# Retention projections of a two-layer network: three rounded products a term replaced by one plain fp32 product, weights in 2 MB chunks

## The chip, the cores and the metric

One core of one Trainium2 chip runs the whole network in one launch. The metric is the device time in microseconds (us), lower is better. Times are those of whole executions; the profile is of one more execution.

## The reference, cut to what matters

Two layers, each a mixer and a mixture of experts, on 256 tokens of width 1024, all in fp32. The mixer of layer 1 is a retention with 8 heads:

```python
p = h @ w_in                                  # 1024 x 6144
q, k, v, g = split(p)                         # 1024, 1024, 2048, 2048
q, k = rope(q), rope(k) * DK ** -0.5
o = head_group_norm(chunkwise_retention(q, k, v), gn_g)
y = silu(g) * o
return y @ w_out                              # 2048 x 1024
```

Ahead of every sublayer `shift, scale, gate = adaln(c, w, b)`, a vector times a 1024 x 3072 matrix (adaLN), then `h = x * (1 + scale) + shift`; behind it `layer_norm(alpha * x + (1 + gate) * y)`. The experts take the tokens with 32 sets of gate, up and down weights (3 MB each set, read once in each layer).

## The kernel before, in words

Five engines run programs of their own, coupled by semaphores; the order on each is written out by hand. Two arenas in SBUF, W (24576 words a partition) and M (16384), are shared out by slices. SP issues all loads, in one order, and waits on its own queue for the place of a load to be free. The order of the network on TensorE: the mixer of layer 0 (convolutions and attention, with the output projection at L1170), `experts(0)`, `turn_x(2)` (L910: x transposed, then copied out as hT with shift and scale by VectorE at L1378 and ScalarE at L675), the retention, `turn_x(3)`, `router(1)`, `experts(1)`.

**Experts.** Per layer 8 quads of 4 experts, 6 chunks of 2 MB each, in a ring of 7 places: six places of 4096 words in W (place j is W[4096 j:4096 (j+1)]) and one in M. `load_chunk` (L494) reloads a place when its chunk was used. Chunk n of a layer takes the place that `PLACE_ORDER` names for n % 7. At a layer's end VectorE closes the sum with L1525, L1528 and the statistics L1383, for each quarter of the output.

**Retention projections.** `w_in` comes as 12 column chunks of 512 (q, k: 0 to 3, v: 4 to 7, gate: 8 to 11), each in two parts of 1 MB (k steps 0 to 3 and 4 to 7), `w_out` in 8 parts. For each part ScalarE rounds the weights to fp32r (`split_hi`, L813), VectorE subtracts (`split_lo`, L1310; the first two are GpSimd's), and TensorE forms three products for each of 4 k steps and 2 halves of the tokens:

```python
pe.matmul(PS[:, n % 4, :], h_hi[:, tok], hi[:, k, :], start=(kk == 0), stop=False)      # L1233
pe.matmul(PS[:, n % 4, :], h_hi[:, tok], lo[:, k, :], start=False, stop=False)          # L1234
ins = pe.matmul(PS[:, n % 4, :], h_lo[:, tok], hi[:, k, :], start=False, stop=(kk == KD - 1))
```

Four PSUM banks take turns (n = 2c + t); ScalarE copies them out (L850, L852, L854) and TensorE waits for the copy of four banks before. The output product (L1289 to L1291) does the same with y, turned by TensorE (`turn_y`, L1270) and rounded. hT itself is split in `h_hi` (L667) and `h_lo` (L1743). The output projection of layer 0 (L1170) has always been plain:

```python
for t in range(TT):                     # 2
    for h in range(2):
        for k in range(KD):             # 8
            ins = pe.matmul(PS[:, 2 * t + h, :], yT0[:, k, P * t:P * (t + 1)],
                            w_out0[k][:, HALF * h:HALF * (h + 1)], start=(k == 0), stop=(k == KD - 1))
```

**Between the chunks** stand, on TensorE: behind chunk 3 `turn_heads(0)` (L1195, waits for GpSimd's `ret_rope(0)`, which starts when chunk 1 is copied out; the copy of chunk 2 waits for it too), behind 4 third 8, behind 5 `turn_heads(1)`, behind 7 third 9, behind 7 to 10 two scores each (L1204, L1205) and behind 8 to 11 two heads each (L1214 to L1216). VectorE multiplies the scores by the decay, takes the statistics of a pair of heads (`pair_var`) and normalizes and gates it (`pair_norm`); ScalarE takes the root between (`pair_rstd`).

**adaLN.** A third is 8 blocks of 512 KB, each added by VectorE (L1345, L1348), two buffers from block 64 on; then TensorE sums over the partitions (`third`, L894, or L898 and L899 for a gate) and VectorE finishes it (L1356 to L1370). `LATE_AT` says how many of the 32 late blocks (thirds 8 to 11) go with each chunk. Thirds 10 and 11 are taken behind the output product. GpSimd also multiplies x by the gain of the last layer norm (L1864, L1865).

## Time and profile before

| what | value |
|---|---|
| median of 3 runs | 986.6 us (985.62 to 987.69) |
| profiled execution, its own time | 984.61 us |
| its span, first to last instruction | 982.7 us |
| mean granted TensorE clock | 0.884 |
| TensorE (PE) busy | 739.0 us, 75% |
| its weight loads (PEld) | 474.8 us, 48% |
| VectorE (DVE) / ScalarE (ACT) / GpSimd (POOL) | 452.7 / 233.7 / 138.3 us |
| HBM read | 305.87 MB, 312 GB/s over the span |

Busy time is a share of the whole span, and the stages differ: a row is to be read with its stretch. Matmuls overlap, so the pitch of their starts tells their cost, and not their duration. "f32" in a row is the width of the elements, for fp32r too.

### The profile page before, as it was taken

How to read it: one execution, taken by the hardware profiler on the slowest of the kernel's cores; microseconds unless marked ns; L12 is line 12 of the kernel's file. 1: busy time of each engine (PE TensorE's matmuls, PEld its weight loads, DVE VectorE, ACT ScalarE, POOL GpSimd, SP SyncE). 2: the span in 40 equal slices, each digit the busy share in tenths (PEclk: the TensorE clock that was granted, in tenths of full speed). 3: DMA queues.
4: the chain of work that ended last, by engine and by line, in shares of the span. 5: the costliest groups of instructions: out<-in, count | busy, mean ns of one | idle time of the engine just before them, and what ended most of it. 6: DMA issues, size and time to landing. Idle time of an engine off the chain costs nothing.

```text
span 982.7 us, 12274 instructions
## 1 busy us (share of the span) xinstructions
PE 739.0 (75%) x5176; PEld 474.8 (48%) x5176; DVE 452.7 (46%) x732; ACT 233.7 (24%) x415; POOL 138.3 (14%) x69
## 2 busy tenths in 40 slices
PE   2599899929776667663897999989938776677853
PEld 2477584625333233321676788868616333233320
DVE  4657765880221012117685975885681220122116
ACT  0025240123111011102433334554033111011101
POOL 0000130060000000016477500000050000000003
PEclk9999788869898898986897999999768988888787
DMA  8989577986999999996484786766535999999992
GB/s 287 363 317 328 166 244 245 346 338 266 408 409 409 409 409 408 409 407 238 152 315 147 264 306 229 267 237 267 217 124 226 409 408 408 409 408 409 408 408 101
DMA packets 93794, 307.74 MB, mean 313 GB/s; under 512 B 10629, under 2 KB 11686, under 8 KB 93610
## 3 DMA queue, kind: packets, MB, share of 16 engines
q1 hardware_dynamic: 93738, 306.94, 81.6%
q8 instruction: 42, 0.69, 0.3%
q14 instruction: 14, 0.11, 0.0%
HBM read 305.87 MB, written 1.05 MB: 312 GB/s over the span
## 4 chain that ended last, share of the span: by engine, by line
DMA 41%; PE 39%; DVE 10%; ACT 3%; SPq 3%; POOL 2%; issue 2%; DVEq 0%; ACTq 0%; POOLq 0%
DMA W<-in_moe_w_up 18%; DMA W<-in_moe_w_gate 10%; DMA M<-in_moe_w_up 5%; DMA W<-in_moe_w_down 5%; PE PS L981 4%; PE PS L1233 4%; PE PS L1234 4%; PE PS L1235 4%; PE PS L1170 3%; PE PS L894 3%; DMA M<-in_ada_mix_w 2%; PE PS L1067 2%; PE PS L1289 2%; PE PS L1291 1%; PE PS L1290 1%
## 5 line engine op out<-in xcount | busy, mean ns | idle before, releaser
L981 PE MATMUL PS<-W,M 128*32 128x256 f32 x1792 | 137.9, 464 | 105.3 <-DMA W<-in_moe_w_gate 52.9
L1536 DVE TENSOR_TENSOR M<-M,PS 128x256 f32<-128x256 f32 x16 | 9.7, 608 | 324.5 <-ACT M L711 324.5
L981 PEld LDWEIGHTS PS<-W,M 128*32 128x32 f32 x1792 | 65.7, 129 | 179.8 <-DMA W<-in_moe_w_up 63.5
L1233 PE MATMUL PS<-w_hi,h_hi 128*128 128x512 f32 x192 | 78.2, 407 | 7.1 <-DVE h_lo L1743 3.7
L1310 DVE TENSOR_TENSOR w_lo<-W,w_hi 128x2048 fp32r<-128x2048 f32 x25 | 63.5, 2539 | 37.8 <-ACT w_hi L813 37.7
L1234 PE MATMUL PS<-w_lo,h_hi 128*128 128x512 f32 x192 | 77.0, 401 | 0.0
L1235 PE MATMUL PS<-w_hi,h_lo 128*128 128x512 f32 x192 | 76.8, 400 | 0.0
L813 ACT ACTIVATE w_hi<-W 128x2048 fp32r<-128x2048 f32 x27 | 51.6, 1915 | 93.8 <-PE PS L1235 93.0
L1881 POOL TENSOR_TENSOR M<-M,gates 128x512 f32<-128x512 f32 x8 | 10.2, 1276 | 438.4 <-DVE M L1515 438.4
L1348 DVE SCALAR_TENSOR_TENSOR M<-M,c_silu 128x1024 f32<-128x1024 f32 x49 | 62.9, 1283 | 19.2 <-DMA M<-in_ada_mix_w 14.6
L711 ACT ACTIVATE M<-PS 128x256 f32<-128x256 f32 x16 | 6.1, 383 | 265.2 <-PE PS L981 265.2
L959 PE MATMUL PS<-M 128*128 128x512 f32 x128 | 62.1, 605 | 2.7 <-DVE M L1525 2.3
L947 PE MATMUL PS<-M 128*128 128x128 bf16 x768 | 49.6, 229 | 12.2 <-DVE M L1504 12.2
L947 PEld LDWEIGHTS PS<-M 128*128 128x128 bf16 x768 | 46.8, 103 | 20.2 <-DVE M L1504 12.5
L704 ACT ACTIVATE M<-PS,mod_c 128x128 f32<-128x128 f32 x128 | 46.5, 467 | 40.1 <-PE PS L947 40.1
L1008 PE MATMUL PS<-W,M 128*32 128x512 f32 x448 | 51.8, 596 | 3.7 <-DMA W<-in_moe_w_down 2.0
L1067 PE MATMUL PS<-hT,W 128*128 128x256 f32 x192 | 47.7, 399 | 0.0
L1864 POOL TENSOR_TENSOR x<-x,ln_g 128x1024 f32<-128x1024 f32 x6 | 15.1, 2512 | 231.1 <-DVE M L1429 167.5
L1233 PEld LDWEIGHTS PS<-w_hi,h_hi 128*128 128x128 f32 x192 | 37.7, 196 | 17.0 <-issue 4.8
L1348 DVE SCALAR_TENSOR_TENSOR hT<-W,c_silu,hT 128x1024 f32<-128x1024 f32 x28 | 44.7, 1595 | 2.5 <-DMA W<-in_ada_ffn_w 1.3
L1234 PEld LDWEIGHTS PS<-w_lo,h_hi 128*128 128x128 f32 x192 | 37.6, 196 | 7.6
L1235 PEld LDWEIGHTS PS<-w_hi,h_lo 128*128 128x128 f32 x192 | 37.3, 194 | 8.1
(270 smaller groups left out, 1114.4 us busy)
## 6 DMA issues: line engine op xcount, KB each, us to landing
W<-in_moe_w_gate SPq DMA_DIRECT2D x28, 2048.0 KB, 23.6
W<-in_moe_w_up SPq DMA_DIRECT2D x28, 2048.0 KB, 23.7
W<-in_moe_w_down SPq DMA_DIRECT2D x28, 2048.0 KB, 23.7
W<-in_ret_w_in SPq DMA_DIRECT2D x24, 1024.0 KB, 6.6
M<-in_ada_mix_w SPq DMA_DIRECT2D x40, 512.0 KB, 5.2
M<-in_ada_ffn_w SPq DMA_DIRECT2D x24, 512.0 KB, 4.9
W<-in_ada_ffn_w SPq DMA_DIRECT2D x24, 512.0 KB, 4.4
M<-in_moe_w_gate SPq DMA_DIRECT2D x4, 2048.0 KB, 24.2
```

The lines of the kernel that those rows point to most:

```text
L704: ins = act.activation(xselT[:, k, :], PS[:, GATH[g], P * (k % 4):P * (k % 4) + P], ACT.Identity, bias=mod_c[:, 2 * l + 1, 0, k:k + 1], sc ...
L813: act.activation(w_hi[n % 2][:, :], raw, ACT.Copy).then_inc(w_hi_ready, 1)
L947: ins = pe.matmul(o, x_parts[j][:, t, k, :], sel[b][:, t].rearrange("p e s -> p (e s)"), start=(t + j == 0), stop=(t + j == TT + 1))
L959: pe.matmul(PS[:, SCAT[t], :], turn[b][:, 2 * P + P * t:2 * P + P * (t + 1)], y_sb[:, HALF * h:HALF * (h + 1)], start=True, stop=True).the ...
L981: ins = pe.matmul(PS[SLOTS * e:SLOTS * (e + 1), GU, FE * u:FE * (u + 1)], xselT[:, k, SLOTS * e:SLOTS * (e + 1)], w[:, e, FE * kk:FE * (kk ...
L1008: ins = pe.matmul(PS[SLOTS * e:SLOTS * (e + 1), DOWN[h], :], turn[b][:, P * k + SLOTS * e:P * k + SLOTS * (e + 1)], w[:, e, HALF * h:HALF ...
L1067: ins = pe.matmul(PS[:, bank, 256 * half:256 * half + 256], w_conv[j][:, k, P * c:P * (c + 1)], hT[:, k, :], start=(k == 0), stop=(k == KD ...
L1233: pe.matmul(PS[:, n % 4, :], h_hi[:, tok], hi[:, k, :], start=(kk == 0), stop=False)
L1234: pe.matmul(PS[:, n % 4, :], h_hi[:, tok], lo[:, k, :], start=False, stop=False)
L1235: ins = pe.matmul(PS[:, n % 4, :], h_lo[:, tok], hi[:, k, :], start=False, stop=(kk == KD - 1))
L1310: eng.tensor_tensor(w_lo[n % 2][:, :], part_raw(n)[0], w_hi[n % 2][:, :].bitcast(F32), ALU.subtract)\
L1348: dve.scalar_tensor_tensor(acc, ada_buf(n), c_silu[:, k:k + 1], acc, ALU.mult, ALU.add).then_inc(ada_used, 1)
```

## The change

The rounded parts go. The projections take whole chunks of 2 MB (8 k steps x 512 columns of `w_in`, 4 k steps x 1024 of `w_out`, 4 of these) in places 3, 4 and 1 of the ring in turn, and hT and y as they are. A chunk's reload waits on SP's queue until the chunk is used, behind four adaLN blocks for each of chunks 0 to 7 and none after. The late adaLN buffers and sums move to place 5. Expert chunk 0 of layer 1 is loaded ahead of the late blocks, the next six at new points. Scores stand behind chunks 6 to 9 and heads behind 7 to 10; `pair_rstd` goes ahead of a chunk's copies; thirds 10 and 11 go into chunks 10 and 11. y is turned and copied by ScalarE and VectorE in turn, with its gain, and the first four turnings precede the output product.

```diff
-RET_PARTS = 2 * RET_CHUNKS
-OUT_PARTS = RV // P // 2
-RAW_PARTS = RET_PARTS + 3
+OUT_CHUNKS = 4
+OUT_K = RV // P // OUT_CHUNKS
+RET_PLACES = (3, 4, 1)
...
-LATE_AT = (3, 3, 2, 3, 3, 3, 3, 3, 3, 3, 2, 1)
+LATE_AT = (4, 4, 4, 4, 4, 4, 4, 4, 0, 0, 0, 0)
...
-PLACE_ORDER = ((3, 4, 0, 1, 2, 5, 6), (3, 4, 5, 0, 1, 2, 6))
+PLACE_ORDER = ((3, 4, 0, 1, 2, 5, 6), (0, 5, 2, 6, 4, 1, 3))
...
-            at = 10240 + D * (n % RING) if n < LATE else 22528 + D * (n % 2)
+            at = 10240 + D * (n % RING) if n < LATE else 20480 + D * (n % 2)
...
-            return M[:, 14336 + D * (m % 2):14336 + D * (m % 2 + 1)] if m < LATE_M else hflat[:, D * (m % 2):D * (m % 2 + 1)]
+            at = (14336 if m < LATE_M else 22528) + D * (m % 2)
+            return (M if m < LATE_M else W)[:, at:at + D]
...
-        mixed = {0: hflat[:, 0:D], 2: M[:, 12288:12288 + D]}
-        w_raw = [W[:, 12288 + 2048 * j:14336 + 2048 * j] for j in range(3)]
-        w_raw_out = [M[:, 2048 * j:2048 * (j + 1)] for j in range(4)]
...
-        w_hi = [rounded(f"w_hi{j}", "W", 4096 * j, 2048) for j in range(2)]
-        w_lo = [rounded(f"w_lo{j}", "W", 4096 * j + 2048, 2048) for j in range(2)]
-        h_hi = rounded("h_hi", "W", 18432, 2048)
-        h_lo = rounded("h_lo", "W", 20480, 2048)
+        gated_y = hflat[:, 0:D]
+
+        def ret_chunk(n):
+
+            ring = n % len(RET_PLACES)
+            at = 4096 * RET_PLACES[ring]
+            k = KD if n < RET_CHUNKS else OUT_K
+            return W[:, at:at + 4096].rearrange("p (k n) -> p k n", k=k), ret_ld[ring], 16 * (n // len(RET_PLACES) + 1)
...
-        yT_hi = rounded("yT_hi", "M", 8192, 4096)
-        yT_lo = rounded("yT_lo", "W", 8192, 4096)
+        yT1 = M[:, 8192:12288].rearrange("p (k t) -> p k t", k=RV // P)
...
+            def load_ret(n):
+
+                dst, ld, _ = ret_chunk(n)
+                src = w_in[:, :, HALF * n:HALF * (n + 1)] if n < RET_CHUNKS else \
+                    w_o1[:, OUT_K * (n - RET_CHUNKS):OUT_K * (n - RET_CHUNKS + 1), :]
+                sp.dma_start(dst, src).then_inc(ld, 16)
...
+            for n, place_used in ((0, 5), (1, 4), (2, 2)):
+                sp.wait_ge(chunk_used, LAYER_CHUNKS - place_used)
+                load_ret(n)
             load_ln(1)
             dense_loads(0)
             load_router(1)
             sp.wait_ge(chunk_used, LAYER_CHUNKS)
             sp.dma_start(W[:, 8192:10240], a["decay"]).then_inc(decay_ld, 16)
+            load_chunk(1, 0)
             late = LATE
             for c in range(RET_CHUNKS):
-                for j in range(LATE_AT[c]):
-                    if j < 2:
-                        load_part(2 * c + 3 + j)
-                    if late == LATE:
-                        sp.wait_ge(h_lo_ready, 2)
+                for _ in range(LATE_AT[c]):
                     load_ada(late)
                     late += 1
-                if LATE_AT[c] < 2:
-                    load_part(2 * c + 4)
+                sp.wait_ge(ret_ps, 2 * (c + 1))
+                load_ret(c + 3)
             assert late == BLOCKS
             load_ln(2)
-            sp.wait_ge(w_lo_ready, RET_PARTS + 2)
-            load_chunk(1, 0)
-            sp.wait_ge(w_lo_ready, RAW_PARTS)
-            sp.wait_ge(ret_ps, 2 * RET_CHUNKS)
+            sp.wait_ge(third_ps, THIRDS)
             load_chunk(1, 1)
-            load_part(RAW_PARTS + 4)
-            sp.wait_ge(ada_used, BLOCKS)
+            sp.wait_ge(ret_y, RH // 2)
             load_chunk(1, 2)
+            sp.wait_ge(out_used, 1)
+            load_ret(RET_CHUNKS + 3)
+            sp.wait_ge(ryT_ps, RH)
+            load_chunk(1, 3)
+            sp.wait_ge(out_used, 2)
+            load_chunk(1, 4)
+            sp.wait_ge(out_used, 3)
+            load_chunk(1, 5)
             sp.wait_ge(y_ps, 8)
-            for n in (3, 4, 5):
-                load_chunk(1, n)
-            sp.wait_ge(x_ready, 6)
             for n in range(6, LAYER_CHUNKS):
                 load_chunk(1, n)
...
-            split_hi(0)
-            split_hi(1)
...
             for c in range(RET_CHUNKS):
-                split_hi(2 * c + 2)
-                split_hi(2 * c + 3)
+                if c >= 8:
+                    pair_rstd(c - 8)
...
-                if c >= 8:
-                    head_out(2 * (c - 8))
-                    head_out(2 * (c - 8) + 1)
-                if c >= 9:
-                    pair_rstd(c - 9)
+                if 7 <= c < 11:
+                    head_out(2 * (c - 7))
+                    head_out(2 * (c - 7) + 1)
...
                 act.wait_ge(ryT_ps, n + 1)
                 for k in (2 * n, 2 * n + 1):
-                    act.activation(yT_hi[:, SEQ * k:SEQ * (k + 1)], PS[:, 4 + n % 4, 256 * (k % 2):256 * (k % 2) + 256], ACT.Copy,
-                                   scale=gn_g[:, k:k + 1]).then_inc(ryT_hi, 1)
-
...
+                    ins = act.activation(yT1[:, k, :], PS[:, 4 + n % 4, 256 * (k % 2):256 * (k % 2) + 256], ACT.Copy,
+                                         scale=gn_g[:, k:k + 1])
+                ins.then_inc(ryT_act, 1)
+
+            for n in range(0, RH, 2):
+                turned_y(n)
...
+            h_ready(2)
             for c in range(RET_CHUNKS):
-                for part in range(2):
-                    m = 2 * c + part
-                    pe.wait_ge(w_lo_ready, m + 1)
-                    pe.wait_ge(h_lo_ready, part + 1)
-                    hi = w_hi[m % 2][:, :].rearrange("p (k n) -> p k n", k=4)
-                    lo = w_lo[m % 2][:, :].rearrange("p (k n) -> p k n", k=4)
-                    for t in range(TT):
-                        n = 2 * c + t
-                        if n >= 4 and part == 0:
-                            pe.wait_ge(ret_sb, n - 3)
-                        for k in range(4):
-                            kk = 4 * part + k
-                            tok = slice(SEQ * kk + P * t, SEQ * kk + P * (t + 1))
-                            pe.matmul(PS[:, n % 4, :], h_hi[:, tok], hi[:, k, :], start=(kk == 0), stop=False)
-                            pe.matmul(PS[:, n % 4, :], h_hi[:, tok], lo[:, k, :], start=False, stop=False)
-                            ins = pe.matmul(PS[:, n % 4, :], h_lo[:, tok], hi[:, k, :], start=False, stop=(kk == KD - 1))
-                        if part == 1:
-                            ins.then_inc(ret_ps, 1)
-                    if part == 0:
-                        ins.then_inc(part_used, 1)
+                w, ld, loaded = ret_chunk(c)
+                pe.wait_ge(ld, loaded)
+                for t in range(TT):
+                    n = 2 * c + t
+                    if n >= 4:
+                        pe.wait_ge(ret_sb, n - 3)
+                    for k in range(KD):
+                        ins = pe.matmul(PS[:, n % 4, :], hT[:, k, P * t:P * (t + 1)], w[:, k, :],
+                                        start=(k == 0), stop=(k == KD - 1))
+                    ins.then_inc(ret_ps, 1)
+                    if t == 0 and c == 10:
+                        pe.wait_ge(decayed, RH)
+                        third(10, 4)
+                    if t == 0 and c == 11:
+                        pe.wait_ge(third_ready, 11)
+                        third(11, 4)
                 if c == 3:
                     turn_heads(0)
                 if c == 4:
@@ -1244,71 +1173,62 @@
                     third(8, 4)
                 if c == 5:
                     turn_heads(1)
-                if c == 7:
+                if c == 6:
                     pe.wait_ge(retT_ready, 8)
                     third(9, 6)
-                if c == 8:
+                    ret_scores(0)
+                    ret_scores(1)
+                if c == 7:
                     pe.wait_ge(third_ready, 10)
-                    pe.wait_ge(ret_sb, 16)
-                if c >= 8:
-                    ret_head(2 * (c - 8))
-                    ret_head(2 * (c - 8) + 1)
                 if 7 <= c < 11:
-                    ret_scores(2 * (c - 7))
-                    ret_scores(2 * (c - 7) + 1)
-            pe.wait_ge(decayed, RH)
+                    p = c - 7
+                    pe.wait_ge(ret_sb, 2 * (4 + p + 1))
+                    ret_head(2 * p)
+                    ret_head(2 * p + 1)
+                    if p < 3:
+                        ret_scores(2 * p + 2)
+                        ret_scores(2 * p + 3)
+            pe.wait_ge(third_ready, THIRDS)
             pe.wait_ge(rhead_sb, 2 * RH)
             def turn_y(n):
                 pe.wait_ge(ret_y, n // 2 + 1)
                 if n >= 4:
-                    pe.wait_ge(ryT_lo, 2 * (n - 3))
+                    pe.wait_ge(ryT_dve if n % 2 else ryT_act, (n - 4) // 2 + 1)
                 for k in (2 * n, 2 * n + 1):
                     for t in range(TT):
                         at = 256 * (k % 2) + P * t
                         ins = pe.transpose(PS[:, 4 + n % 4, at:at + P], o1[:, t, P * k:P * (k + 1)], ident)
                 ins.then_inc(ryT_ps, 1)
-            for n in range(3):
+            for n in range(4):
                 turn_y(n)
             pe.wait_ge(ret_sb, 2 * RET_CHUNKS)
-            for j in range(OUT_PARTS):
-                m = RET_PARTS + j
-                pe.wait_ge(w_lo_ready, m + 1)
-                pe.wait_ge(ryT_lo, 2 * (j + 1))
-                hi = w_hi[m % 2][:, :].rearrange("p (k n) -> p k n", k=2)
-                lo = w_lo[m % 2][:, :].rearrange("p (k n) -> p k n", k=2)
+            for j in range(OUT_CHUNKS):
+                w, ld, loaded = ret_chunk(RET_CHUNKS + j)
+                pe.wait_ge(ld, loaded)
+                pe.wait_ge(ryT_act, j + 1)
+                pe.wait_ge(ryT_dve, j + 1)
                 for t in range(TT):
                     for h in range(2):
-                        cut = slice(HALF * h, HALF * (h + 1))
-                        for k in range(2):
-                            kk = 2 * j + k
-                            tok = slice(SEQ * kk + P * t, SEQ * kk + P * (t + 1))
-                            pe.matmul(PS[:, 2 * t + h, :], yT_hi[:, tok], hi[:, k, cut], start=(kk == 0), stop=False)
-                            pe.matmul(PS[:, 2 * t + h, :], yT_hi[:, tok], lo[:, k, cut], start=False, stop=False)
-                            ins = pe.matmul(PS[:, 2 * t + h, :], yT_lo[:, tok], hi[:, k, cut], start=False, stop=(kk == RV // P - 1))
-                        if j == OUT_PARTS - 1:
+                        for k in range(OUT_K):
+                            kk = OUT_K * j + k
+                            ins = pe.matmul(PS[:, 2 * t + h, :], yT1[:, kk, P * t:P * (t + 1)],
+                                            w[:, k, HALF * h:HALF * (h + 1)], start=(kk == 0), stop=(kk == RV // P - 1))
+                        if j == OUT_CHUNKS - 1:
                             ins.then_inc(y_ps, 1)
-                if j < OUT_PARTS - 1:
-                    ins.then_inc(part_used, 1)
-                if j + 3 < RH:
-                    turn_y(j + 3)
-            pe.wait_ge(ryT_lo, RV // P)
-            third(10, 4)
...
+                if j < OUT_CHUNKS - 1:
+                    ins.then_inc(out_used, 1)
+                if j < 2:
+                    turn_y(2 * j + 4)
+                    turn_y(2 * j + 5)
...
-        def split_lo(eng, n):
-
-            eng.wait_ge(w_hi_ready, n + 1)
-            eng.tensor_tensor(w_lo[n % 2][:, :], part_raw(n)[0], w_hi[n % 2][:, :].bitcast(F32), ALU.subtract)\
-               .then_inc(w_lo_ready, 1)
...
-                dve.wait_ge(ryT_hi, 2 * n + 2)
+                dve.wait_ge(ryT_ps, n + 1)
                 for k in (2 * n, 2 * n + 1):
-                    dve.scalar_tensor_tensor(yT_lo[:, SEQ * k:SEQ * (k + 1)], PS[:, 4 + n % 4, 256 * (k % 2):256 * (k % 2) + 256],
+                    ins = dve.tensor_scalar(yT1[:, k, :], PS[:, 4 + n % 4, 256 * (k % 2):256 * (k % 2) + 256],
+                                            gn_g[:, k:k + 1], None, ALU.mult)
+                ins.then_inc(ryT_dve, 1)
...
             late = LATE
             for c in range(RET_CHUNKS):
-                split_lo(dve, 2 * c + 2)
-                if c >= 9:
-                    pair_var(c - 9)
-                ada_sum(late)
-                split_lo(dve, 2 * c + 3)
-                if c == RET_CHUNKS - 1:
-                    turned_y(0)
-                    turned_y(1)
-                if c >= 9:
-                    pair_norm(c - 9)
...
-                if c == 7:
+                if c == 6:
                     third(9, 6)
...
-                if 7 <= c < 11:
-                    decayed_scores(2 * (c - 7))
-                    decayed_scores(2 * (c - 7) + 1)
-                for n in range(1, LATE_AT[c]):
-                    ada_sum(late + n)
-                late += LATE_AT[c]
-            pair_var(RH // 2 - 1)
+                if 6 <= c < 10:
+                    decayed_scores(2 * (c - 6))
+                    decayed_scores(2 * (c - 6) + 1)
+                if c >= 9:
+                    pair_norm(c - 9)
+                if c >= 8:
+                    pair_var(c - 8)
+                if c >= 10:
+                    third(c, 4)
+                for _ in range(LATE_AT[c]):
+                    ada_sum(late)
+                    late += 1
+            turned_y(1)
+            turned_y(3)
             pair_norm(RH // 2 - 1)
-            turned_y(2)
-            for n in range(3, RH + 1):
-                split_lo(dve, RET_PARTS + n - 1)
-                if n < RH:
-                    turned_y(n)
+            turned_y(5)
+            turned_y(7)
             residual(2, 0)
             variance(2, 0)
             residual(2, 1)
@@ -1842,8 +1748,6 @@
             normal(2, 1)
-            third(10, 4)
...
@@ -1902,8 +1806,6 @@
             x_with_gain(0)
             residual_ahead(0)
-            split_lo(pool, 0)
-            split_lo(pool, 1)
             x_with_gain(1)
```

## Rows read from the trace of the kernel before

**Rows 1.** The page: GB/s in 40 slices; one costly group (busy, mean ns).

```profile
...
GB/s 287 363 317 328 166 244 245 346 338 266 408 409 409 409 409 408 409 407 238 152 315 147 264 306 229 267 237 267 217 124 226 409 408 408 409 408 409 408 408 101
...
L1348 DVE SCALAR_TENSOR_TENSOR hT<-W,c_silu,hT 128x1024 f32<-128x1024 f32 x28 | 44.7, 1595 | 2.5 <-DMA W<-in_ada_ffn_w 1.3
...
```

**Rows 2.** The windows: us, busy (x records) of each engine, PEclk, DMA share, GB/s.

```profile
...
170.30:184.20 13.90, 13.90 (x34) 6.37 (x34) 13.13 (x18) 0.20 (x1) 0.00 (x0) 1.00 0.73 245
471.50:697.40 225.90, 213.76 (x937) 175.12 (x938) 162.43 (x176) 87.98 (x96) 58.36 (x27) 0.96 0.64 238
585.00:590.00 5.00, 5.00 (x17) 4.07 (x16) 3.69 (x7) 0.00 (x0) 0.00 (x0) 0.67 0.77 264
...
```

**Rows 3.** The chain of waits: start us, us, what.

```profile
...
446.55 0.70 DVE M L1525
...
449.61 4.80 DVE M L1528
...
461.38 0.71 DVE stats L1383
...
697.54 3.58 PE PS L894 x16
...
964.71 0.70 DVE M L1525
...
972.60 0.70 DVE stats L1383
...
```

**Rows 4.** The instructions of line L1233: ns min/median/max, first and last start.

```profile
...
L1233 PE MATMUL PS<-w_hi,h_hi x192: 389/389/793, 471.5 to 641.7; 128*128 128x512 f32 x192
...
```

**Rows 5.** Timeline of TensorE, rounded products and third 8: start us, us.

```profile
...
540.63 0.39 PE L1234 MATMUL PS<-w_lo,h_hi 128*128 128x512 f32 x1
...
541.76 1.02 PE L898 MATMUL PS<-hT,cst 128*128 128x512 f32 x2
...
```

**Rows 6.** The instructions of line L1170, the output projection of layer 0.

```profile
...
L1170 PE MATMUL PS<-M x32: 592/592/1199, 149.7 to 183.6; 128*128 128x512 f32 x32
...
L1170 PE MATMUL PS<-W,M x32: 592/592/593, 154.9 to 182.7; 128*128 128x512 f32 x32
...
```

**Rows 7.** Timeline of TensorE, second half of that projection and its successor.

```profile
...
170.19 2.84 PE L1170 MATMUL PS<-M 128*128 128x512 f32 x6
...
184.03 0.64 PE L894 MATMUL PS<-cst,M 128*128 128x1 f32 x3
```

**Rows 8.** Timeline of TensorE: heads turned, third 9, heads and scores, x turned.

```profile
...
556.88 1.91 PE L1195 MATMUL PS<-cst,M 128*128 128x128 f32 x16
...
580.43 3.74 PE L894 MATMUL PS<-cst,hT 128*128 128x1 f32 x16
...
597.96 0.59 PE L1214 MATMUL PS<-M,W 128*128 128x256 f32 x2
...
601.78 0.48 PE L1233 MATMUL PS<-w_hi,h_hi 128*128 128x512 f32 x1
...
708.97 3.67 PE L910 MATMUL PS<-cst,x 128*128 128x128 f32 x16
...
```

**Rows 9.** Line L1195, turned heads: what its engine waited for (us, times).

```profile
...
  POOL M L1324: 8.3, 2
...
```

**Rows 10.** Timeline of GpSimd, first and last operation of the first rotation.

```profile
...
498.09 2.92 POOL L1318 TENSOR_TENSOR W<-M,trig_r 128x512 f32<-128x512 f32 x1 [18.70 <-ACT M L850]
...
521.53 1.26 POOL L1324 TENSOR_TENSOR M<-W 128x512 f32<-128x512 f32 x1
```

**Rows 11.** Timeline of ScalarE at the start of the retention.

```profile
...
469.13 1.00 ACT L675 ACTIVATE hT<-PS,mod_c 128x256 f32<-128x256 f32 x2
...
```

**Rows 12.** Timeline of VectorE, last residual and normalization of the retention.

```profile
...
700.35 0.67 DVE L1393 TENSOR_TENSOR M<-PS,gates 128x512 f32<-128x512 f32 x1
...
703.97 0.81 DVE L1411 TENSOR_SCALAR x<-x,mv,rstd 128x1024 f32<-128x1024 f32 x1 [0.27 <-ACT rstd L684]
...
```

**Rows 13.** The page's DMA issues: KB each, median us to landing.

```profile
...
W<-in_ada_ffn_w SPq DMA_DIRECT2D x24, 512.0 KB, 4.4
...
```

89 lines of the change are left out of this document (8 added, 81 removed).

## The prediction

> **What bounds the kernel now.** I read the page first, for the traffic: the two expert stages move 408 to 409 GB/s for slice after slice, and the stretch between them about half of that [rows 1]. So the expert stages wait for their weights and nothing in this change makes those fewer; what can move is the time from the last expert weights of layer 0 (about 446 us) to the first expert product of layer 1. Of that, the windows show 471.5 to 697.4 us, the retention products: TensorE is busy 213.8 of 225.9 us, idle only 12.1, at a mean clock of 0.96, while the DMA moves 238 GB/s [rows 2]. TensorE is the bound there, so a change is worth what it does to TensorE's own work, plus the 12.1 us of waits, plus what it takes from the two ends of the stretch.
>
> The ends are read from the chain of waits [rows 3]. Ahead of the stretch, VectorE's closing sums of layer 0 run from 446.55 to the last statistics at 461.38, 14.8 us. The same code at the end of layer 1 runs from 964.71 to 972.60, 7.9 us. The difference sits in additions at L1528, one of which takes 4.8 us in layer 0 [rows 3], while GpSimd runs the first two subtractions of `split_lo`. Behind the stretch, thirds 10 and 11 stand on TensorE from 697.5 [rows 3], and the turning of x is queued behind them.
>
> **The change part by part.** *The products.* A term of the retention was three rounded matmuls of 128x512; it is one plain fp32 matmul now. The old count is one record each: 12 chunks x 2 parts x 2 x 4 = 192 terms and 192 records at L1233 [rows 4]. Five records start in 541.76 - 540.63 = 1.13 us, so 0.226 us each and 0.68 us a term [rows 5]. The new kind is in the trace already, the output projection of layer 0, which the code writes as 2 x 2 x 8 = 32 matmuls of the same shape. It has 64 records [rows 6]: a plain matmul is two records. The second half, 16 matmuls, starts at 170.19 and its successor at 184.03, at full clock [rows 2, 7]: 13.84 / 16 = 0.865 us a term. Reading one record as one matmul would halve the price and turn the sign, so this is the step on which all depends. There are 192 terms in the projections and 64 in the output product, 256 in all: before 768 x 0.226 = 173.6 us, after 256 x 0.865 = 221.4 us. The arithmetic on TensorE grows by 47.8 us.
>
> *What else stands on TensorE in the stretch*, at full-clock rows [rows 5, 8]: two turnings of heads of 16 transposes, at most 1.9 us by its row and 1.7 to the next start, 3.3; the 32 transposes of y, the same kind, 3.3; third 8 and, newly inside, third 11, four pairs of records about 1.05 us apart, 4.1 each, 8.2; third 9 and, newly inside, third 10, 3.7 by the row and 3.6 to the next start, 7.2; four times two heads with two scores, 597.96 to 601.78, 3.8 each, 15.3. Half clock: the stretch began cold before too, and I keep 2.1 us. Behind third 9 the window from 585 shows a granted clock of 0.67 [rows 2], some 3.4 us at 1.2 GHz, worth 1.7 us; third 10 is the same work, so 3.4 for both. Hand-overs 0.5. Sum 221.4 + 3.3 + 3.3 + 8.2 + 7.2 + 15.3 + 2.1 + 3.4 + 0.5 = 264.7 us, if nothing waits. The same terms for the kernel before give 173.6 + 29.6 + 12.1 idle, and up to 9 for the clock (0.96 of full over 225.9 us is 18 us at half): 224 against 225.9 measured. So the stretch grows by 38.8 us.
>
> *Waits that go.* All 12.1 us are given back above; 8.3 of them stand ahead of the turning of heads, which waited for GpSimd's rotation [rows 9]. `ret_rope(0)` on GpSimd starts when chunk 1 is copied out. The rotation took 24.8 us, 498.09 to 522.8 [rows 10], against two chunks of 10.9. Two chunks are now 27.7 us, and VectorE, without the subtractions, disturbs GpSimd less. The cover is those two chunks; its margin is 3 us in the worst case and about 7 if GpSimd is slowed only by the adaLN sums.
>
> *The start.* Without `split_lo` on GpSimd the closing sums need 7.9 us as in layer 1, 6.9 less. ScalarE's second pair of hT copies starts at 469.13 only because a rounding copy of 1.06 us stands ahead, and the first product waited for `h_lo` until 471.5 [rows 4, 11]; without them hT is ready at 469.1. Together the stretch starts at 462.2 instead of 471.5: 9.3 us gained.
>
> *The end.* The thirds are gone from here. VectorE's residual also follows closer, since each of the four last accumulations takes 3.5 us (four terms), more than VectorE's three operations of about 0.7 on a half: behind the last product only L1393 at 700.35 to the normalization at 703.97 + 0.81 stay, 4.4 us [rows 12], then the second half of the turning, 1.8 (half of 3.67 [rows 8]). Before, the turning started at 708.97, and 15.3 us lay between the last product (697.4) and its end (712.6); now 6.4. 8.9 us gained.
>
> *Loads.* A 1 MB part becomes a 2 MB chunk in three places, and each chunk's reload stands on SP's queue behind four adaLN blocks in two buffers, which wait for VectorE's sums. One block lands in 4.4 us [rows 13], a sum takes 1.6 [rows 1]: two buffers turn in 6.0, four blocks in 12.0, against 13.8 of a chunk. The queue may be slower than that for some chunks; a reload has the two chunks behind it as cover, 27 us. The reload of chunk 3 is the tightest. From 443 us on the queue holds three chunks, the gains, decay (its place unchanged), the expert chunk that now comes forward and two blocks, 11 MB, 28 us at 409 GB/s: 471. Two more blocks wait for VectorE, to about 476, and the reload lands near 485; it is needed at 506. From chunk 3 on VectorE waits for TensorE's heads and scores ahead of its sums; both have over 10 us in hand. In chunks 8 to 10 ScalarE stands in `pair_rstd` ahead of the copies out; about 13 us behind the chunk's end they are done, and TensorE needs the bank at 18. Expert chunks 1 to 6 load during the output product and land before the routing ends, as before. The 32 roundings and 32 subtractions that go lay beside TensorE's products (ScalarE is busy 88 of 225.9 us there, VectorE 162 [rows 2]) and are costed at nothing beyond the waits above. Scores and heads stand one product chunk earlier; they cost TensorE the same, and their cover is the same products.
>
> **Sum.** +38.8 - 9.3 - 8.9 = +20.6 us on the profiled execution's own 984.6: 1005.2. The median of the runs stands 2.0 above that execution; I say 1006.
>
> **The rivals.** *Cheap products.* TensorE would be spaced by its weight loads, which are busy 6.4 of 13.9 us in the plain stretch and 175 of 225.9 in the old one [rows 2]: loads fall from 768 to 512 records. If a term cost only its two loads (6.37 / 34 = 0.19 us each, 0.38), the stretch would lose 124 us and the kernel would end near 881, faster. The point is whether a second record may start within 0.4 us of the first; 32 records in 13.84 us say no, and I give it 0.03.
> The Trainium skill ("TensorE: Matmul & The Clock Gate", Back-to-back issue gap) has a sustained spacing of about 131 ns for matmuls of 512 columns in a real stream; an estimate by that page, with two such matmuls for each plain record (0.43 us against 0.226), is 256 x 4 x 0.131 = 134 us for the products, which would make the change faster. The trace disagrees: 0.226 us is the closest spacing of its 512-column records.
> *The rope wait comes back.* GpSimd, slowed by adaLN sums and by its own late start, needs over 27.7 us; TensorE stands behind chunk 3, cools, and copies of chunk 2 wait too. At the old size this is 8.3 us [rows 9] and 2 of clock: 1016. Chance 0.06.
> *A late chunk.* The block-by-block queue turns slower than 13.8 us, say 16.5 with a 2 MB load inside each turn; over eight turns 22 us, less 14 or more of cover, so up to 8: 1013. 0.05.
> *No change*: some 20 us more of hidden waits in the old stretch than I see. The terms leave 2 us unexplained, so 0.02.
> A bound on my own sum: all half-clock terms absent and cooler work behind, 5.5 and 2 us less; 998. Above, the rope case.
>
> **Numbers.** The forecast itself has 0.84. The range 998 to 1016 leaves out the cheap products, no change and the tail of the waits. About 0.2% is what a measurement of this kernel tells from no change. Faster takes the cheap products and a remainder, 0.04; same 0.02; slower 0.94.
>
> **What would show it.** Right: plain terms of two records at 0.43 us, 512 records for 256 terms; a first product near 462; the closing additions (now L1528) all near 0.7 to 1 us; no idle over 1 us behind chunk 3 (index from 0); last output product near 727; no thirds between it and the turning of x; expert stages unchanged. Wrong: one record a term, a gap before the heads are turned, TensorE waiting for a load of `ret_w_in`, or a clock below 0.9 within the chunks.

## The result, and the profile after

The changed kernel is slower: 1002.59 us in the median of 4 runs (996.34 to 1008.14) against 987.14 us of the kernel before beside it (985.62 to 988.02), a ratio of 1.0197 with a 95% interval of 1.014 to 1.0253. The two medians by themselves stand 1.0157 apart, inside that interval: that the kernel is slower is clear, whether by more than 2% is not. Its profiled execution took 997.64 us, its span is 995.9 us, 13.2 more than before.

From the page of the changed kernel, the traffic in 40 slices and three costly groups (busy, mean ns of one, idle before and its releaser):

```profile
GB/s 295 359 299 336 212 251 233 400 214 385 409 408 409 410 409 408 409 399 300 288 235 281 203 253 145 144 145 284 212 79 173 408 409 408 409 409 409 409 409 105
...
L1160 PE MATMUL PS<-W,hT 128*128 128x512 f32 x384 | 169.2, 599 | 1.2 <-DVE hT L1298 1.2
...
L1268 DVE SCALAR_TENSOR_TENSOR W<-W,c_silu 128x1024 f32<-128x1024 f32 x28 | 41.5, 1483 | 31.5 <-DMA W<-in_ada_ffn_w 18.4
...
L1218 PE MATMUL PS<-W,M 128*128 128x512 f32 x128 | 55.5, 593 | 0.2 <-DVE M L1711 0.2
```

The expert stages read at 408 to 410 GB/s as in [rows 1]; between them the kernel now moves less, down to 144 in the projections. The two lines of products have 384 + 128 = 512 records for the 256 terms, and TensorE's whole idle time ahead of them is 1.4 us.

The windows of the changed kernel (us, busy of PE, PEld, DVE, ACT, POOL with records, granted clock, DMA share, GB/s): the whole stretch, its first 13.4 us, and 6 us that hold most of third 9 and what follows it.

```profile
457.60:719.70 262.10, 261.90 (x704) 129.66 (x704) 86.70 (x149) 33.49 (x61) 46.65 (x28) 0.99 0.62 225
...
457.60:471.00 13.40, 13.38 (x27) 5.88 (x28) 0.75 (x1) 0.60 (x1) 9.34 (x4) 0.87 0.81 317
...
564.00:570.00 6.00, 6.00 (x22) 5.47 (x23) 1.04 (x4) 0.10 (x1) 0.00 (x0) 0.75 0.22 88
```

Against [rows 2] every engine but TensorE does less (VectorE 86.7 for 162.4 us, ScalarE 33.5 for 88.0, weight loads 129.7 for 175.1), the waits fall from 12.1 to 0.2 us, the clock rises from 0.96 to 0.99, and the stretch is 36.2 us longer all the same. An engine that was never idle for long got more to do; what the others were relieved of is worth only the waits.

The timeline of TensorE in the changed kernel (start us, us, line, records, idle before):

```profile
457.62 56.94 PE L1160 MATMUL PS<-W,hT 128*128 128x512 f32 x128 [1.22 <-DVE hT L1298]
514.39 1.91 PE L1127 MATMUL PS<-cst,M 128*128 128x128 f32 x16
516.14 13.90 PE L1160 MATMUL PS<-W,hT 128*128 128x512 f32 x32
529.88 1.02 PE L830 MATMUL PS<-W,cst 128*128 128x512 f32 x2
...
563.31 3.73 PE L826 MATMUL PS<-cst,W 128*128 128x1 f32 x16
...
629.73 3.73 PE L826 MATMUL PS<-cst,W 128*128 128x1 f32 x16
633.32 7.11 PE L1160 MATMUL PS<-W,hT 128*128 128x512 f32 x16
...
662.90 13.97 PE L1218 MATMUL PS<-W,M 128*128 128x512 f32 x32 [0.19 <-DVE M L1711]
...
692.20 27.63 PE L1218 MATMUL PS<-W,M 128*128 128x512 f32 x64
722.78 1.16 PE L842 MATMUL PS<-cst,x 128*128 128x128 f32 x8 [2.95 <-DVE x L1330]
...
757.53 5.39 PE L913 MATMUL PS<-W,M 128*32 128x256 f32 x96 [1.60 <-ACT M L659]
```

A chunk of 16 terms is 32 records in 529.88 - 516.14 = 13.74 us, 0.86 a term and 0.43 a record. The first four chunks come without a break, and the heads are turned right behind them (no wait ahead of 514.39). Behind third 10 (629.73) the half chunk takes 7.11 us, where the one ahead of it takes 7.03 (from 622.86).

The two ends in the chain of waits of the changed kernel (start us, us, what):

```profile
442.02 0.70 DVE M L1444
...
449.18 0.70 DVE M L1447
...
449.90 0.70 DVE stats L1303
...
457.62 1.19 PE PS L1160
```

The closing sums of layer 0 now take 7.9 us to the last statistics, as those of layer 1 did in [rows 3], and the products start 15.6 us behind the first closing addition instead of 471.5 - 446.55 = 25.0. Behind the last product (719.7) the experts start at 757.53, after 37.8 us, where before it was 744.27 - 697.4 = 46.9. The first expert product in the timeline of TensorE of the kernel before:

```profile
744.27 7.11 PE L981 MATMUL PS<-W,M 128*32 128x256 f32 x128 [1.59 <-ACT M L704]
```

So the stages between the two profiles add up to -9.4 + 36.2 - 9.0 = +17.8 us. The spans differ by 13.2, since in this execution the part ahead of the change ran 4.5 us shorter (442.02 against 446.55); the experiments return to that. The expert stage of layer 1 takes 238.4 us in both.

### The profile page after: what moved, and what is told of

The parts are those of the page before. It is cut to its first block, busy times and chain, and to the rows that moved or that the text cites. A ratio compares the mean times of both kernels' runs of the same rounds, so it can differ in the third digit from the quotient of the medians.

```text
span 995.9 us, 11615 instructions
## 1 busy us (share of the span) xinstructions
PE 772.1 (78%) x4920; PEld 421.8 (42%) x4920; DVE 363.4 (36%) x692; ACT 173.3 (17%) x375; POOL 113.7 (11%) x67
## 4 chain that ended last, share of the span: by engine, by line
PE 46%; DMA 40%; DVE 9%; SPq 2%; issue 2%; ACT 1%; DVEq 0%
DMA W<-in_moe_w_up 20%; PE PS L1160 17%; DMA W<-in_moe_w_gate 10%; PE PS L1218 6%; DMA W<-in_moe_w_down 5%; PE PS L913 4%; PE PS L1102 3%; PE PS L999 3%; PE PS L826 3%; DMA M<-in_moe_w_up 2%; DMA M<-in_ada_mix_w 1%; PE PS L991 1%; SPq L476 1%; PE PS L879 1%; DVE M L1268 1%
## 5 line engine op out<-in xcount | busy, mean ns | idle before, releaser
L913 PE MATMUL PS<-W,M 128*32 128x256 f32 x1760 | 135.6, 465 | 102.3 <-DMA W<-in_moe_w_up 50.0
L1160 PE MATMUL PS<-W,hT 128*128 128x512 f32 x384 | 169.2, 599 | 1.2 <-DVE hT L1298 1.2
L1160 PEld LDWEIGHTS PS<-W,hT 128*128 128x128 f32 x384 | 73.1, 193 | 91.1 <-issue 89.5
L891 PE MATMUL PS<-M 128*128 128x512 f32 x128 | 62.1, 605 | 2.7 <-DVE M L1444 2.3
L1218 PE MATMUL PS<-W,M 128*128 128x512 f32 x128 | 55.5, 593 | 0.2 <-DVE M L1711 0.2
L1268 DVE SCALAR_TENSOR_TENSOR W<-W,c_silu 128x1024 f32<-128x1024 f32 x28 | 41.5, 1483 | 31.5 <-DMA W<-in_ada_ffn_w 18.4
L999 PEld LDWEIGHTS PS<-hT,W 128*128 128x128 f32 x192 | 38.2, 203 | 5.8 <-issue 0.3
L913 PE MATMUL PS<-M 128*32 128x256 f32 x288 | 23.7, 485 | 18.0 <-DMA M<-in_moe_w_up 9.5
L1434 DVE TENSOR_TENSOR M<-M,PS 128x512 f32<-128x512 f32 x48 | 33.0, 687 | 11.2 <-PE PS L891 11.2
L1218 PEld LDWEIGHTS PS<-W,M 128*128 128x128 f32 x128 | 24.1, 190 | 29.6 <-issue 29.6
L891 PEld LDWEIGHTS PS<-M 128*128 128x128 f32 x128 | 21.3, 189 | 33.4 <-issue 20.8
```

What stands on the lines that cost most here:

```text
L891: pe.matmul(PS[:, SCAT[t], :], turn[b][:, 2 * P + P * t:2 * P + P * (t + 1)], y_sb[:, HALF * h:HALF * (h + 1)], start=True, stop=True).the ...
L913: ins = pe.matmul(PS[SLOTS * e:SLOTS * (e + 1), GU, FE * u:FE * (u + 1)], xselT[:, k, SLOTS * e:SLOTS * (e + 1)], w[:, e, FE * kk:FE * (kk ...
L999: ins = pe.matmul(PS[:, bank, 256 * half:256 * half + 256], w_conv[j][:, k, P * c:P * (c + 1)], hT[:, k, :], start=(k == 0), stop=(k == KD ...
L1160: ins = pe.matmul(PS[:, n % 4, :], hT[:, k, P * t:P * (t + 1)], w[:, k, :], start=(k == 0), stop=(k == KD - 1))
L1218: ins = pe.matmul(PS[:, 2 * t + h, :], yT1[:, kk, P * t:P * (t + 1)], w[:, k, HALF * h:HALF * (h + 1)], start=(kk == 0), stop=(kk == RV // ...
L1268: dve.scalar_tensor_tensor(acc, ada_buf(n), c_silu[:, k:k + 1], acc, ALU.mult, ALU.add).then_inc(ada_used, 1)
```

## The experiments

They ran in three groups; the kernel before measured 982.17 us beside the first four, 980.53 beside the next four and 986.28 beside the last. Ratios are to those.

**1. The changed kernel again** (no edit), to size the spread of one profile.

> The changed kernel once more, unaltered. Its four runs gave 996 to 998 and 1007 to 1008, while those of the kernel before lay within 2.4 us. Theory: the retention stretch is the same in every run (262 us, TensorE without waits) and the spread comes from elsewhere; the ratio is again about 1.02 and the profile shows a stretch of 261 to 265 us. Rival: the wait for the rotated heads or a late 2 MB chunk comes back in some runs, 8 to 10 us; then a profile of a run near 1008 shows a gap of TensorE inside the retention.

Measured: 996.02 us (994.66 to 997.07, 6 runs), ratio 1.0125 (1.0099 to 1.015); span 995.1, first product at 457.0, experts from 756.77. The stages repeat to within 1 us. The median of the runs is 6.6 us below that of the first chip, and the ratio is below the 1.02 that was expected. The profile is of an execution of 996.9 us, so it can't say what those near 1008 held; experiment 8 looks again.

**2. One k step of the projections left out**: the price of a term, and whether anything stands close behind TensorE. The output lacks the eighth k step of each projection.

```diff
-                    for k in range(KD):
+                    for k in range(KD - 1):
```

> The changed kernel without the last of 8 k steps in each projection chunk (24 of 192 terms left out). Theory, TensorE sets the stretch at 0.865 us a term: 24 x 0.865 = 20.8 us less than the changed kernel. Rival, a term costs its two weight loads (0.38): 9 us less. Rival, the loads of chunks set the stretch: 0 to 5 us less.

Measured: 982.95 us (974.67 to 986.98, 10 runs), ratio 0.9989 (0.9961 to 1.0017). TensorE is still never idle, as the window of the projections shows:

```profile
461.20:647.00 185.80, 185.80 (x496) 94.08 (x497) 72.32 (x123) 28.06 (x50) 46.21 (x28) 0.96 0.66 232
```

From the first product to the first turning of y they take 647.08 - 461.19 = 185.9 us, in the changed kernel 660.81 - 457.62 = 203.2, so 17.3 us went. 24 terms at 0.865 are 20.8 us. The other 3.5 are in two rows of the timeline of TensorE, where pieces follow a third:

```profile
512.75 12.18 PE L1160 MATMUL PS<-W,hT 128*128 128x512 f32 x28
...
528.88 13.98 PE L1160 MATMUL PS<-W,hT 128*128 128x512 f32 x28
...
610.87 6.17 PE L1160 MATMUL PS<-W,hT 128*128 128x512 f32 x14
...
620.47 7.95 PE L1160 MATMUL PS<-W,hT 128*128 128x512 f32 x14
```

The same 28 records take 12.18 or 13.98 us, the same 14 records 6.17 or 7.95: 1.8 us each, part of it at the lower granted clock (0.96 over the window against 0.98 in experiment 1). The price of a term holds, and here the clock took back a sixth of what fewer terms gave. The rival of 0.38 us a term, 9 us in all, falls. The median fell by less than the stretch, by 13.1 us against experiment 1: in this profile the first product starts at 461.19, 4.2 us later than there, ahead of anything that the edit touches.

**3. Thirds 10 and 11 back behind the output product** (and the load of expert chunk 1 behind them), all else as changed.

```diff
-                    if t == 0 and c == 10:
-                        pe.wait_ge(decayed, RH)
-                        third(10, 4)
-                    if t == 0 and c == 11:
-                        pe.wait_ge(third_ready, 11)
-                        third(11, 4)
...
+            third(10, 4)
+            third(11, 6)
...
             turn_x(3)
```

> The changed kernel with thirds 10 and 11 taken behind the output product again, and expert chunk 1 loaded behind them. Theory: the stretch loses 3.6 + 4.1 = 7.7 us (9.4 with the half clock behind third 10), the end gains what stands between the last product and the turned x, 11.6 + 3.7 instead of 6.4, 8.9 us: the sum is within 2 us of the changed kernel. Rival: moving them was a gain of its own, the kernel is 5 to 9 us slower than the changed one.

Measured: 999.6 us (995.64 to 1003.56, 4 runs), ratio 1.015 (1.0108 to 1.0191). The timeline of TensorE:

```profile
690.71 27.63 PE L1212 MATMUL PS<-W,M 128*128 128x512 f32 x64
...
763.42 5.39 PE L913 MATMUL PS<-W,M 128*32 128x256 f32 x96 [1.60 <-ACT M L659]
```

The stretch from the first product (463.9) to the last one's end is 254.4 us, 7.7 shorter than in the changed kernel; from there to the experts it is 45.1, 7.3 longer. With a start that was 1.5 us longer in this execution that makes 329.9 us between the last expert product of layer 0 (433.52) and the first of layer 1, against 328.8. By the profile, moving the two thirds shifts some 7.5 us from the end into the middle and is no gain of its own: most of the 8.9 us at the end and of what thirds 10 and 11 add to the stretch are one thing. The median is 3.6 us above that of experiment 1, more than the 2 us expected, but the intervals of the two ratios overlap, and two of the four runs lie near 996.

**4. The kernel before without GpSimd's subtractions**: VectorE takes both, ahead of and behind its copies of hT.

```diff
+            split_lo(dve, 0)
             h_banks(2)
...
+            split_lo(dve, 1)
             dve.wait_ge(h_lo_ready, 2)
...
-            split_lo(pool, 0)
-            split_lo(pool, 1)
```

> The kernel before, with the first two subtractions given to VectorE, one ahead of the copies of hT and one behind the two halves of h_lo, and none on GpSimd. Theory: the closing additions of layer 0 take 7.9 us instead of 14.8; the first subtraction costs 2.3 us of which 1.8 fall into VectorE's wait, the second is hidden: the retention starts 6 us earlier, 981 us against 987. Rival: the additions are slow for another reason (GpSimd's own work on the sums): no change, or 1 to 3 us slower by the added subtractions.

Measured: 979.02 us (970.91 to 981.78, 12 runs), ratio 0.9939 (0.9909 to 0.997). The chain of waits:

```profile
447.94 0.70 DVE M L1525
448.67 1.41 DVE M L1528
...
455.50 0.70 DVE M L1528
456.23 0.70 DVE stats L1383
...
466.38 0.76 PE PS L1233
```

18.4 us from the first closing addition to the first product instead of 25.0, 6.5 saved, and the stretch behind it stays as it was (226.7 us, TensorE busy 213.9). So about 6.5 of the 9.4 us at the start come from GpSimd standing clear, and no plain product is needed for them. By its interval this version is faster than the kernel before, by 0.3 to 0.9%; the median fell by 3.2 us, where 6 were expected.

**5. Half of the k steps left out** (`range(KD - 4)`), to reach the covers named in the prediction. The output lacks k steps 4 to 7 of each projection.

> The changed kernel with only 4 of 8 k steps in each projection chunk (96 of 192 terms left out); a chunk is 6.9 us of products. If nothing else set the pace, TensorE would save 96 x 0.865 = 83 us. Theory, the covers named in the prediction end here: four adaLN blocks turn in about 12 us and a chunk's load stands behind them, so chunks 3 to 10 come every 12 to 13 us at best, and the rotation (17 to 25 us) is longer than two chunks; waits of TensorE on loads of the projection weights and ahead of the turning of heads appear, the kernel loses only 45 to 60 us. Rival, the loads have cover at this size too: 75 us or more.

Measured: 965.15 us (2 runs), ratio 0.9825 (0.9757 to 0.9893), where 96 terms at 0.865 are 83 us. That is 40.4 us less than the changed kernel beside it (experiment 8) and 30.9 less than in experiment 1; 45 to 60 were expected. The waits return one after the other in the timeline of TensorE:

```profile
495.41 1.97 PE L1127 MATMUL PS<-cst,M 128*128 128x128 f32 x16 [0.79 <-POOL M L1244]
503.96 9.00 PE L1160 MATMUL PS<-W,hT 128*128 128x512 f32 x16 [6.59 <-DMA W<-in_ret_w_in]
516.95 1.12 PE L830 MATMUL PS<-W,cst 128*128 128x512 f32 x2 [3.99 <-DVE M L1662]
...
545.91 3.96 PE L826 MATMUL PS<-cst,W 128*128 128x1 f32 x16 [4.07 <-DVE M L1662]
...
596.20 1.19 PE L1146 MATMUL PS<-M,W 128*128 128x256 f32 x2 [10.02 <-ACT M L769]
```

The rotation, the reloads of weights and the adaLN sums are the covers that the prediction named; the copies of the turned heads (L1662) stand behind the sums on VectorE. The largest wait, 10.0 us ahead of the heads for ScalarE's copies of the heads before (L769), has the same root. These copies stand on ScalarE behind `pair_rstd` (L776), which in its timeline waits for VectorE's statistics, and these stand behind sums that wait for their blocks (the last sum starts at 588.37, after 1.7 us of waiting for its load):

```profile
592.90 0.21 ACT L776 ACTIVATE W<-W 128x4 f32<-128x4 f32 x1 [28.60 <-DVE W L1689]
```

The prediction had `pair_rstd` ahead of the copies, but counted only the banks of the projections behind it, and not the heads. And behind waits 16 records take 9.00 us for 7.03. From the first product (462.96) to the last one's end (686.9) this profile has 223.9 us, 38.2 fewer than the changed kernel. So some 45 of the 83 us came back in the stretch: 30.6 us of idle TensorE for 0.2, and the rest as slow pieces at a mean clock of 0.90 for 0.99. With an eighth of the terms gone (experiment 2) nothing waited. The other engines stand close below TensorE, and in the changed kernel TensorE alone is the bound.

**6. The kernel before without its third product** (`h_lo` with `hi`, and `yT_lo` with `hi`; the output lacks these terms).

> The kernel before without the third product of each term (h_lo by w_hi, y_lo by w_hi), 256 of 768 records left out; roundings and subtractions stay. Theory, TensorE set the old stretch: 256 x 0.226 = 57.9 us less. Rival, the splitting was close behind: a part is then 3.6 us of products, but rounding (1.92) and subtraction (2.29) in front of products into two buffers turn in 7.8 us for two parts, 3.9 each, and VectorE has 5 to 6 us of work for each part with the adaLN sums: 35 to 50 us less, with waits on w_hi and w_lo.

Measured: 951.26 us (948.62 to 955.52, 4 runs), ratio 0.9698 (0.9642 to 0.9754). 256 products at 0.226 are 57.9 us; the median fell by 29, less than the 35 to 50 that even the rival allowed. The window of its stretch, and two of TensorE's waits in it (us in total, times, longest):

```profile
465.80:665.00 199.20, 167.64 (x690) 133.56 (x691) 164.19 (x178) 87.99 (x96) 61.86 (x27) 0.91 0.75 270
```

```profile
PE PS L1233 <- DVE w_lo L1308: 15.4, 9, 3.6
...
PE PS L1195 <- POOL M L1322: 9.4, 2, 6.2
```

TensorE's idle time is 31.6 us for 12.1, half of it for the lower parts of the weights, and its clock is 0.91 for 0.96: that is where the other half of the gain went. The rounded form had a floor of its own close below: rounding and subtracting cost little with three products (3.5 us of waits of TensorE for `w_lo`), as the prediction took it, and bind with two.

**7. Experiment 4 with other places for the adaLN sums**, to keep VectorE's sums away from the rotation on GpSimd.

```diff
-LATE_AT = (3, 3, 2, 3, 3, 3, 3, 3, 3, 3, 2, 1)
+LATE_AT = (4, 4, 1, 1, 3, 3, 3, 3, 3, 3, 2, 2)
```

> The kernel before without subtractions on GpSimd (as in the last experiment) and with LATE_AT = (4, 4, 1, 1, 3, 3, 3, 3, 3, 3, 2, 2): three adaLN blocks fewer beside the first rotation. Theory, GpSimd's rotation is slowed by VectorE's operations with two inputs in SBUF: it takes 21 to 23 us instead of 24.8, the wait of TensorE ahead of the first turning of heads falls from 8 us to about 5, the kernel gains 2 to 4 us on the last one. Rival, GpSimd is slowed by the two subtractions of w_lo per chunk, which stay: no change.

Measured: 975.28 us (971.5 to 981.8, 12 runs), ratio 0.9934 (0.9902 to 0.9966), no change against experiment 4 (0.9939). The rotation takes 24.7 us as before. TensorE no longer waits for it (3.9 us in experiment 4; the 8 us of the expectation count that wait twice), but it waits longer for `w_lo`:

```profile
PE PS L1233 <- DVE w_lo L1310: 6.9, 4, 2.6
```

against 4.2 us in experiment 4. The experiment does not separate sums from subtractions, for its edit did not clear the rotation: VectorE waits for the blocks, and four adaLN operations and three subtractions lie beside it as in the kernel before. The rows do separate them. In the changed kernel the rotation has four sums beside it and no subtraction, and takes 19.0 us; four of its twelve operations take 2.1 to 2.3 us instead of 1.26, each beside a sum. A row of GpSimd and one of VectorE there:

```profile
490.42 2.23 POOL L1238 TENSOR_TENSOR W<-M,trig_r 128x512 f32<-128x512 f32 x1
```

```profile
490.24 1.28 DVE L1268 SCALAR_TENSOR_TENSOR W<-W,c_silu 128x1024 f32<-128x1024 f32 x1 [1.08 <-DMA W<-in_ada_mix_w]
```

In the kernel before seven of the twelve are longer, and the longest stand beside subtractions:

```profile
505.44 3.33 POOL L1321 TENSOR_TENSOR W<-M,trig_r 128x512 f32<-128x512 f32 x1
```

```profile
504.25 3.37 DVE L1310 TENSOR_TENSOR w_lo<-W,w_hi 128x2048 fp32r<-128x2048 f32 x1
```

So both slow the rotation: four sums by 3.8 us over 12 x 1.26 = 15.1, and three subtractions by nearly 6 more, to 24.8.

**8. The changed kernel a third time**, since its runs lay 10 us apart.

> The changed kernel unaltered, for one more profile. Theory: the retention stretch is 261 to 266 us, without waits; its differences are pieces at half clock behind thirds 8, 9 and 10, 1.8 us each; third 2 in layer 0 runs at full clock (4.2 us) or half (7.5 to 8 us). A run near 1007 would have most of these. Rival: a wait inside the stretch.

Measured: 1005.59 us (1003.55 and 1007.63), ratio 1.0237 (1.0164 to 1.0309), span 1001.7. The first product starts at 457.25 as ever. The timeline of TensorE in the stretch, and then at the end of the last experts:

```profile
633.08 9.82 PE L1160 MATMUL PS<-W,hT 128*128 128x512 f32 x16
...
973.02 5.51 PE L891 MATMUL PS<-M 128*128 128x512 f32 x8
```

Behind third 10 the half chunk takes 9.82 us where the first profile has 7.11, 2.7 more (1.8 were expected): the stretch is 264.8 us for 262.1, with no new wait in it. The 8 records of L891 take 5.51 us where the first profile has 3.85, and with its neighbours of the last experts the stage of layer 1 takes 241.5 for 238.4 us. The span is 5.8 us longer than the first, 2.7 in the stretch and 3.1 in the last experts, and in both places the rows that grew are TensorE's, with the same work in them. The windows of the same work in the first profile of the changed kernel, and then in this one (the column ahead of the DMA share is the granted clock):

```profile
633.30:640.20 6.90, 6.90 (x17) 3.15 (x18) 3.07 (x16) 2.28 (x4) 0.00 (x0) 1.00 0.00 0
964.00:979.00 15.00, 12.26 (x81) 4.47 (x82) 5.14 (x8) 2.86 (x4) 8.71 (x7) 1.00 0.74 294
```

```profile
633.00:642.80 9.80, 9.80 (x18) 4.32 (x19) 3.13 (x16) 2.34 (x4) 0.00 (x0) 0.72 0.00 0
967.00:982.00 15.00, 13.53 (x76) 5.02 (x76) 4.04 (x6) 0.98 (x2) 6.01 (x5) 0.68 0.71 283
```

Full clock in both places there, 0.72 and 0.68 here, behind the same code.

**9. The kernel before again** (no edit), for layer 0.

> The kernel before, unaltered, to size what a run of an unchanged kernel moves and to look at layer 0 once more. Theory (the 4.5 us that layer 0 differed by between the two first profiles are a state of the granted clock during third 2 of the adaLN, not work of either kernel): the ratio holds 1.0; in the profile the stretch of retention products is 226 us within 2, and the output projection of layer 0 begins either near 145 us, with third 2 at 1.05 us a pair of records, or near 149.5, with pairs at 2.07 us. Rival (the old kernel is slower in layer 0 in every execution, so 4.5 us of the difference belong to the change): it begins at 149.5 again whatever the clock of third 2.

Measured: 985.97 us (983.27 to 987.0, 10 runs), ratio 0.9997 (0.9977 to 1.0016); span 981.4. It fell between the two forecasts: the output projection of layer 0 begins at 146.46, but the pairs of third 2 show the lower clock all the same. The timeline of TensorE:

```profile
103.68 2.07 PE L898 MATMUL PS<-M,cst 128*128 128x512 f32 x2
105.69 2.07 PE L899 MATMUL PS<-gates,cst 1*128 1x512 f32 x2
```

The rival falls: that start is 144.4 (experiment 6), 146.5, 147.4, 149.7 and 150.5 in the profiles of the old kernel and its variants, and 143.4, 144.8, 145.4, 149.0, 149.0 and 149.5 in those of the changed one and its variants. Layer 0 moves by some 6 us between executions in either. The theory holds in part: third 2 ran at full clock in the three profiles of the changed kernel and in experiment 6, and slower in all the others. Its four pairs take 4.2 us at full clock, 7.1 in the first profile of before and 6.6 in this one, so it is 2.4 to 2.9 of the 6 us, and not all.

## Why the prediction held, and which terms were off

*What bounds the stretch*: held. TensorE is busy 261.9 of 262.1 us, and the relief of three other engines bought nothing beyond the waits.

*The price of a term*: held, and it decided the sign. A plain product is two records at 0.43 us; 16 terms take 13.74 us where the output projection of layer 0 took 13.84 [rows 7]. Experiment 2 confirms the price by leaving terms out. The Trainium skill ("FP8 and Floating Point Precision", TensorE Precision Notes) counts a true fp32 product as four passes through the array. The trace agrees: a quarter of 0.865 is 0.216, beside 0.226 us for a rounded product of the same shape. Three rounded products at 0.226 were given for one plain at 0.865, 1.28 times their 0.68. No run exchanges the products alone, with the chunks, places and order left as they are: what the products cost apart from the rest is read from these rows and from experiment 2.

*The stretch*, +38.8 forecast, +36.2 measured. The mis-sized term is the clock behind the thirds: 3.4 us were set for thirds 9 and 10, and in the first profile only third 9 was followed by it (0.75 in the window from 564). In experiment 8 third 10 was followed by it too, and that stretch measures 264.8 us. The term is one that comes and goes by execution; that the stretch came out 2.6 us below the forecast in this profile is in part chance. The cold start is there as forecast: a clock of 0.87 over 13.4 us is 3.5 us at half of it, worth 1.7 where 2.1 stood.

*The waits that go.* The 12.1 us went, but the prediction has them placed wrongly. It puts 8.3 of them ahead of the turning of heads; [rows 9] counts one wait twice there, for the matmuls (3.92 us) and for their weight loads (4.34). The timeline of TensorE in the kernel before:

```profile
522.85 3.11 PE L1195 MATMUL PS<-cst,M 128*128 128x128 f32 x16 [3.92 <-POOL M L1324]
```

The others are 3.5 us for `w_lo`, 3.0 ahead of the first turning of y and 1.7 for the lower part of y. The sum took the whole 12.1 and is not touched; the rival of the rotation, priced with 8.3, was priced at twice the wait of that trace.

*The start*, -9.3 forecast, -9.4 measured, and experiment 4 shows the larger part of its cause alone. *The end*, -8.9 forecast (its parts, 4.4 and 1.8, make 6.2 where the sum has 6.4), -9.0 measured; experiment 3 shows that it is bought with nearly as much in the middle.

*The covers.* The rotation had 14.5 us in hand (499.9 to 514.39) where 3 to 7 were forecast. This step was wrong in size, on both sides. The cover was 33.5 us and not 27.7: the rotation starts at 480.94, when the first half of the tokens of chunk 1 is copied out, and not at the end of that chunk. And it takes 19.0 us, where 24.8 was the worst case and 20.7 the margin of 7, since the three subtractions beside it are gone (experiment 7). The reloads landed in time; TensorE waited for none, though VectorE waited 18.4 us for adaLN blocks, which now land in 6.2 us for 4.4 [rows 13]. Both rivals on waits fell. Experiment 5 shows where they would have come true.

*The total.* +20.6 us were forecast, the like stages give +17.8, and the medians differ by 15.5 us on the first chip, by 13.9 in experiment 1 and by some 25 in experiment 8. The sum over the stages was good to 3 us; the rest lies in layer 0 and in the last experts, which the change does not touch and which move either kernel by several us. The granted clock is a part of that (2.4 to 2.9 us of 6 in layer 0, 3.1 in the last experts of experiment 8); what else moves layer 0 stays open. That the median fell within 998 to 1016 owes something to the chip: in experiment 1 it was 996.02, below the range, since both kernels ran some 5 us or more shorter there. And 984.6 + 20.6 + 2.0 is 1007.2; the prediction says 1006 and gives no reason for the difference. One thing stays open: third 2 was slow in all four profiles of the old kernel and its variants that keep three products, and in three of six of the changed one and its variants. If that is more than chance, 1 to 2 us of the difference lie there; the runs can't tell.

*The rival of cheap products* fell with the records. The Trainium skill's sustained 131 ns for matmuls of 512 columns ("TensorE: Matmul & The Clock Gate", Back-to-back issue gap) is seen in neither kernel: the closest spacing is 0.226 us rounded and 0.216 a pass in the plain form. The weight loads do fall, as that rival says, from 175.1 to 129.7 us busy, and the time rises: they are not the bound.

## What to carry to other kernels

Count the records of an operation in the trace before pricing it: one line of code was two records of 0.43 us here, and reading them as one would have turned the sign. Replacing k cheap operations by one dear one pays only if the engine that runs them is not the bound, or if the sum there falls; relief of other engines is worth the waits that it removes (12.1 us here) and not their busy time (75.7 us of VectorE's). Then look for what came along with a change and stands without it: taking two subtractions off GpSimd gave 0.6% on the old kernel by itself (0.3 to 0.9% by its interval).

## What the hardware showed that was not expected

**VectorE's addition waits out GpSimd's subtraction.** In the kernel before, GpSimd's two subtractions (timeline of GpSimd) and VectorE's additions of [rows 3] overlap so:

```profile
449.35 9.40 POOL L1310 TENSOR_TENSOR w_lo<-W,w_hi 128x2048 fp32r<-128x2048 f32 x2
```

Each subtraction takes 4.7 us. The addition that starts at 449.61 ends at 454.41, some 0.4 us behind the end of the first; the one that starts at 455.75 takes 3.57 and ends some 0.6 behind the end of the second. Alone it takes 0.70 (experiment 4). It is held for the whole of the other engine's instruction, not slowed in proportion. The Trainium skill ("SBUF — State Buffer", SBUF: two separate sides) describes it so: the two engines share a pair of ports, as an exclusive lock held for the whole instruction, also by a VectorE operation with two inputs in SBUF. The times here agree.

**The same half chunk behind the same third** took 7.11 and 9.82 us in two executions of one kernel, so the clock behind such a stretch is, in one profile, one draw. Three looks at one kernel gave spans of 995.9, 995.1 and 1001.7 us; two at the other gave 982.7 and 981.4.
